# Token-mixer blocks of the sample half change places, and the tokens come back earlier by another DMA queue

## The diff under test

Round 2 swaps its sets: even blocks use the one in the tokens' place, odd ones the one in `reg`. Block 6 is then the last in the tokens' place, and the reload of the tokens is issued after block 6 instead of after block 7, by SyncE's queue instead of GpSimd's; its order is by feature pairs, both tiles in turn. The last piece of tile 3 waits for the gate matmuls of block 7, whose weights lie there. The first block waits for the norm of tile 3, and the second for block 7 of round 1; before it was the other way round. The plans of all engines are woven anew; each stream's own steps stay as they are, save 573 extra matmuls in place of 577 and 8 steps fewer on GpSimd.

```diff
@@ def before(r, c)
-    return (1, 7) if c == 0 else None if c == 1 else (2, c - 2)
+    return None if c == 0 else (1, 7) if c == 1 else (2, c - 2)
@@ PLAN
...
@@ def set_of(r, c)
-            return SETS[c % 4 if r == 0 else c % 3 if r == 1 else 4 + c % 2]
+            return SETS[c % 4 if r == 0 else c % 3 if r == 1 else 5 - c % 2]
@@ act_mixer
-                        if (r, c) == (2, 1):
+                        if (r, c) == (2, 0):
                             e.wait_ge(S["n_tm"], n_t(NK[(0, 0, 3)], 7))
@@ dve_front, xevict
                     if r == 2 and c < 2:
-                        e.wait_ge(S["pads"], 5)
+                        e.wait_ge(S["pads"], 4 + c)
@@ pool_late
             e.wait_ge(S["ms_ok"], 24)
-            for i in range(8):
-                tt, q = 2 + i // 4, i % 4
-                e.dma_start(out=x_fm[:, tt, 2 * q:2 * q + 2, :], in_=d_xin[tt][:, 2 * q:2 * q + 2, :]).then_inc(S["xq%d" % i], 16)
-                yield
             e.dma_start(out=wsT, in_=d_cm_w_s).then_inc(S["ws"], 16)
@@ sync_all
             e.dma_start(out=d_stout, in_=stfm[:].rearrange("p c s z -> p (c s z)")).then_inc(S["stout"], 16)
+
+            e.wait_ge(S["ms_ok"], n_c(2, 6))
+            for q in range(4):
+                for tt in (2, 3):
+                    if (tt, q) == (3, 3):
+                        e.wait_ge(S["yg_mm"], g_last(2, 7))
+                    e.dma_start(out=x_fm[:, tt, 2 * q:2 * q + 2, :], in_=d_xin[tt][:, 2 * q:2 * q + 2, :]).then_inc(S["xq%d" % (4 * tt - 8 + q)], 16)
             e.wait_ge(S["ms_ok"], 24)
```

More of the change, by code:

```diff
@@ L329 @@
     "pe": """
[L330 to L337, removed]
@@ L338 @@
-        F M F2 M3 F M F2 M2 F M F M F M F M F6 M3 F2 M15 F M F11 M F81 M F15 M F112 M F28
+        D Z28 D Z45 D Z22 D Z2 P Z6 D Z22 D Z22 D Z22 D Z8 D Z13 P7 M P M P3 M3 P M P M3 P M4 P7 M3 Z3 M Z3 M Z2 M P M4 D Z17 D Z16 P Z15 D Z6 M Z2 M Z3 M Z3
+        M Z3 M Z2 M Z3 M Z3 M3 D Z25 D Z23 D Z14 M Z18 D Z5 M Z5 P M3 D Z8 D F D F M D F M F D P8 M P M P D P D M P M D M P M3 P M2 P M P M F6 P F P M2 F P
+        M2 F P M2 Z34 M Z3 F Z3 M Z2 M P M P F5 P F Z7 F4 M3 F M2 Z9 M F2 D F M Z3 M F M2 Z2 F2 D F Z6 F M2 Z10 M Z3 M Z3 M Z3 M F3 D Z10 M Z2 D M Z14 F2 P
@@ new lines @@
+        Z9 F2 Z7 F7 Z23 P Z28 F8 P8 Z5 F P8 M2 P F4 Z5 F P F4 P F P F P M2 F P M2 F P M2 F P M2 F M2 F5 M F P M2 F M2 F P M2 F P M2 P M F3 P F P M2 F P M2 F
+        P M2 F M2 D F M2 F3 P F M2 P M2 F P M2 F P M2 F M2 F Z13 F2 D F M2 F M2 F P M2 F P M2 F P M2 P F3 D F M2 F P M2 F P M2 F P M2 F P M2 F P F2 D F P M F
+        M2 F M2 F M2 F M3 F2 D F3 M2 D F M2 F M2 F M2 F D F6 D F D F M6 F14 M10 F M F12 M3 F2 M2 F16 D F17 M F2 D F6 M2 F2 D F6 M3 F2 D F9 D M2 F2 D F3 D F5
+        D F D F5 D F5 M3 F2 D F6 M3 F2 D F6 M8 D F M3 F M F2 M3 F M F2 M3 F M F D F M3 F D M F2 M3 F2 M D F M F M2 F M D F M F M F5 M3 D F2 M15 F M F11 M F29
@@ L339 @@
+        M F21 M2 F8 M19 F M2 F M F M F M2 F M F M F M F M2 F M F2 M3 F M F2 M3 F M F2 M3 F2 M F M F M F5 M3 F2 M15 F M F11 M F81 M F13 M F114 M F28
     """,
     "act": """
-        S N7 M53 N M N3 M5 N M N M N M N M N M5 N M2 N M2 N2 M N2 M4 N M8 N M5 N M2 N M2 N M2 N6 M2 F M11 F M F M6 F M7 F M5 F2 M4 F M3 N2 M N2 M3 N M2 N2 M
-        N2 M N2 M N22 M N2 M N4 F V F V M2 F M2 V M2 F V M6 F M3 F M F M3 F M2 V M2 V M13 V M2 F V M6 F M3 F M2 F M2 V M2 F V M9 F M F M4 V M2 F V M7 F M3 F
-        M F M4 F M5 V M F M V M2 V M F V M2 F M4 F M26 F3 N F N F4 N F N F N F N2 F N23 F5 N7 F N2 F N3 F N F N M N3 F N3 F N2 F2 M3 F3 M2 F5 M3 F4 M3 F4 M3
@@ L344 @@
-        F3 M15 F2 M2 F4 N5 F N2 F N2 F N3 F N4 F N F N14 F N2 F N2 F N3 F N4 F N F N M N F N3 F N3 F N M18 F M F M2 F2 M2 F M F M F M6 N4 F N F N2 F N3 F N4
-        F N3 F N F N2 F N2 F N3 F N F18 N6 F N F N2 F N F35 N4 F N F5 N12
+        S N7 M55 N3 M N M3 N M N2 M2 N2 M N2 M N2 M26 N2 M N M3 N M2 N M N M3 N M N M2 N2 M N2 M N M4 F M4 F2 M F M10 F M4 F2 M4 F M4 N4 M2 N M2 N2 M N2 M N2
+        M N2 M N20 M N2 M N4 F V F V M2 F M2 V M2 F V M6 F M3 F M F M3 F M4 V M3 V M8 V M2 V M6 F M5 F M F M4 V M2 F V M6 F M4 F M2 F M4 F M4 V M2 V M3 F M F
@@ L346 @@
+        M2 F M4 F V M4 V M2 F M2 V M F M V M F M4 F M25 F N F7 N4 F N2 F N2 F N3 F N18 F5 N4 F N3 F N5 F N F N M N2 F N4 F N2 F2 M3 F3 M2 F5 M3 F4 M3 F4 M8 F
+        M2 F2 M10 F2 N4 F N F N2 F N3 F N5 F N2 F N F N2 F N2 F N3 F N6 F N F N2 F N2 F N5 F N2 F N M N F N2 F N2 F N3 F M18 F M F M2 F2 M2 F M2 F M6 N4 F N
+        F N2 F N3 F N5 F N2 F N F N2 F N2 F N3 F N F18 N9 F2 N F36 N4 F N F5 N12
     """,
     "dve": """
-        S N8 D2 N6 P7 M P3 M P5 M P M3 P M3 P M2 P M3 P4 M P M17 D M2 D M2 N2 M N4 M D2 N2 M4 P M5 P M P F3 P2 F2 P2 F P M F P2 M F P2 M P M2 N2 M N M N M N2
@@ L349 @@
[L349 to L356, removed]
+        S N8 D2 N6 P7 M P3 M P5 M P M3 P M3 P M2 P M3 P4 M P M20 D M N D N M N6 M P3 D P M P M D P M P M P M P M P M P M5 F4 P F P F M P M F P M F P M P M5 N
@@ new lines @@
+        M2 N P N P M N2 P N2 P N P M3 F M F2 M F2 M F M2 F M F M3 P2 F2 M4 F M F2 M F M F M F D M2 D M2 F3 N2 F N2 F N2 F N F N F M10 N2 F N2 F N2 F N2 F5 P
+        N2 P N4 P N2 P F3 P F P F P F2 P M F M F2 M2 F M F2 M P F2 M F M P F M2 P F3 M P M F P M F M F M P F M3 F2 M2 P F M F P F M F M2 F P F M2 F M F M F M
+        F M F M P F M F P M F M P M2 F M F2 M P F2 M P F M F M F M P F2 M3 F P F2 M F M F M F M2 F2 M F2 M F M F M F2 M2 F M F M F3 M F M F2 M D M D M2 F M6
+        F14 M10 F N2 F N F2 N F N2 F N F N F6 M2 F N F N M N2 M N F N F N F N F16 N3 F N2 F N F N2 F5 N2 F N2 F N F N3 F26 D F D F26 M8 F M6 F M4 F M2 F M3 F
@@ new lines @@
+        M5 F M2 F M3 F M5 F M2 F M3 F M5 F M2 F M3 F M F M4 F M2 F M4 F M4 F M2 F M3 F M F M2 F2 D F M3 D M2 F2 M15 F2 N2 F N F N F N F N2 F N F5 N2 F N F2 N
+        F N2 F N F N F18 N2 F N F2 N F2 N F N2 F N F5 N3 F N F2 N F N2 F N F3 M9 F M F M8 F M2 F M3 F M F M4 F M2 F M4 F M4 F M2 F M4 F M4 F M2 F M3 F M5 F
+        M2 F M3 F M F M4 F M2 F M3 F M F M2 F3 M5 F2 M15 F2 N2 F N F N F N F N2 F N F5 N2 F N F2 N F N2 F N F N F70 N8 F4 N3 F N F2 N F N2 F N F109 N3 F N F2
+        N F N F N F N F15 N F N F2 N F2 N13
@@ L357 @@
     """,
     "pool": """
-        S4 R8 L8 W6 K3 R6 K6 W R8 W2 R2 W9 R3 W R6 K4 R2 W2 R5 W8 K R2 K W2 R2 W R4 K W3 R4 K W3 R3 K W3 K R3 W3 R3 W4 R3 W R8 X8 W X5 W X W R2 W3 R2 W2 R15
-        W2 R5 W R9 W R3 W2 R3 W2 K R3 K R2 K2 R2 K R2 K R2 K2 R2 W8 R12 W8 K3 R2 K2 R2 K R K R K R2 W5 R24 X2 R2 X2 R2 X R2 X R6 X R2 X R2 X R2 X
+        S4 R8 L8 W6 K3 R6 K6 W R8 W2 R2 W10 R9 K4 R3 W2 R4 W8 K R2 K W2 R2 W R4 W2 K W R3 K R W3 K W R3 W4 R3 W K W2 R3 W2 R3 W R8 X6 W3 R2 W5 R17 W2 R5 W R9
+        W R3 W2 R3 W2 K3 R3 K2 R2 K R2 K R2 K R2 W8 R14 W8 K2 R2 K3 R2 K R K R K R2 W5 R24 X2 R2 X2 R2 X R2 X R6 X R2 X R2 X R2 X
```

## The computation

```python
def rglru_mixer(h, h0, w_in, conv_w, conv_b, ga_w, ga_b, gx_w, gx_b, lam, w_out):
    x, y = jnp.split(h @ w_in, 2, axis=-1)
    y = jax.nn.gelu(y)
    x = conv_centred(x, conv_w, conv_b)                  # width 4
    r, ig = sigmoid(xh @ ga_w + ga_b), sigmoid(xh @ gx_w + gx_b)   # 16 heads, two directions
    log_a = -LRU_C * r * softplus(-lam)
    a, bx = exp(log_a), sqrt(-expm1(2 * log_a)) * (ig * x)
    hf, hb = linear_scan(a[0], bx[0], forward), linear_scan(a[1], bx[1], backward)
    return ((hf + hb) * y) @ w_out

def layer(x):
    x = x + gate1 * mixer(modulate(rmsnorm(x)))
    h = modulate(rmsnorm(x))
    return x + gate2 * ((silu(h @ w_gate) * (h @ w_up)) @ w_down)
```

## Baseline

| | |
|---|---|
| Measured time, median (lowest of the runs) | 1523.35 us (1520.74) |
| Profiled execution, its time / span of the slowest core | 1520.41 / 1518.8 us |
| TensorE busy | 1457.6 us, 96% (61.2 us of the span not busy) |
| VectorE / ScalarE / GpSimd busy | 894.4 / 644.1 / 194.1 us |
| Extra matmuls (L547) | 577, 78.8 us busy, the last at 428.2 us |
| Chain that ended last | PE 84%, DMA 8%, issue 4%, ACT 2%, DVE 2% |
| Second load of the sample tokens | 8 transfers of 512 KB |

### Its profile

How to read it: one execution, slowest core, us unless ns; L and a number is a source line. 1 busy time by engine, 2 the same in 40 slices (tenths; PEclk the granted TensorE clock), 3 DMA queues, 4 the chain that set the end, 5 groups by cost and what they waited for, 6 DMA issues and landing times.

```text
span 1518.8 us, 22114 instructions; the slowest of 8 cores (1503.6 to 1518.8 us)
## 1 busy us (share of the span) xinstructions
PE 1457.6 (96%) x7197; PEld 683.8 (45%) x7197; DVE 894.4 (59%) x1304; ACT 644.1 (42%) x861; POOL 194.1 (13%) x353
## 2 busy tenths in 40 slices
PE   5987999999999899999999999999999999999997
PEld 4453545444444345344444444444444444444444
DVE  1687777756768646543329947629945435543446
ACT  2695887667777315450121126732035014201023
POOL 4201112112121210011101110011100000101000
PEclk9998999999999999999999999999999999999999
DMA  9996459457356894357455344341424436964303
GB/s 177 173 192 100 102 90 185 74 101 113 65 93 111 180 160 75 70 97 125 86 103 97 64 84 72 56 82 30 70 48 84 78 55 132 185 120 79 75 1 111
DMA packets 50063, 151.68 MB, mean 100 GB/s; under 512 B 5410, under 2 KB 11298, under 8 KB 49444
## 3 DMA queue, kind: packets, MB, share of 16 engines
q0 software_dynamic: 45184, 133.32, 50.8%
q1 hardware_dynamic: 4772, 16.96, 3.3%
HBM read 270.94 MB, written 8.42 MB: 184 GB/s over the span
## 4 chain that ended last, share of the span: by engine, by line
PE 84%; DMA 8%; issue 4%; ACT 2%; DVE 2%; POOL 0%; DVEq 0%; ACTq 0%; POOLq 0%
PE pb L864 37%; PE pb L879 18%; PE pb L729 5%; PE pb L799 4%; PE pb L779 4%; PE pb L615 3%; PE pb L547 2%; PE pb L682 2%; DMA ringF<-ffn_u 2%; DMA ringM<-lru_w_out 2%; PE pb L582 2%; PE pb L634 2%; PE pb L835 1%; DMA ringF<-modw 1%; PE pb L696 1%
## 5 line engine op out<-in xcount | busy, mean ns | idle before, releaser
L864 PE MATMUL pb<-h,ringF 128*128 128x512 bf16 x2624 | 585.0, 379 | 12.0 <-DMA ringF<-ffn_u 9.8
L864 PEld LDWEIGHTS pb<-h,ringF 128*128 128x128 bf16 x2624 | 254.4, 98 | 322.4 <-issue 21.1
L879 PE MATMUL pb<-FS,ringF 128*128 128x512 bf16 x1312 | 294.3, 381 | 0.0
L987 ACT ACTIVATE tff<-pb 128x512 f32<-128x512 f32 x176 | 104.8, 595 | 434.1 <-PE pb L864 427.5
L1393 DVE SCALAR_TENSOR_TENSOR tff<-tff,pb 128x512 f32<-128x512 f32 x176 | 120.6, 685 | 196.9 <-ACT tff L987 196.5
L1404 DVE SCALAR_TENSOR_TENSOR x_fm<-pb,modT,x_fm 128x512 f32<-128x512 f32 x200 | 149.0, 749 | 111.9 <-PE pb L879 110.1
L879 PEld LDWEIGHTS pb<-FS,ringF 128*128 128x128 bf16 x1312 | 127.6, 98 | 153.4 <-issue 5.2
L1397 DVE TENSOR_TENSOR FS<-tff,pb 128x512 bf16<-128x512 f32 x176 | 120.6, 685 | 74.8 <-PE pb L864 72.8
L938 ACT ACTIVATE h<-x_fm 128x1024 bf16<-128x1024 f32 x76 | 77.0, 1048 | 120.1 <-DVE x_fm L1300 78.6
L1155 DVE SCALAR_TENSOR_TENSOR tmpn<-x_fm,amod,rstd 128x512 f32<-128x512 f32 x120 | 86.6, 746 | 31.3 <-ACT rstd L950 26.6
L964 ACT ACTIVATE h<-tmpn,modT 128x512 bf16<-128x512 f32 x120 | 83.3, 718 | 36.7 <-DVE tmpn L1155 36.5
(11 more groups left out here) (205 smaller groups left out, 1484.1 us busy)
## 6 DMA issues: line engine op xcount, KB each, us to landing
ringF<-ffn_g POOLq DMA_DIRECT2D x45, 512.0 KB, 6.1
ringF<-ffn_u POOLq DMA_DIRECT2D x45, 512.0 KB, 6.8
ringF<-ffn_d POOLq DMA_DIRECT2D x36, 512.0 KB, 7.2
ringF<-modw POOLq DMA_DIRECT2D x34, 512.0 KB, 8.4
x_fm<-xin SPq DMA_DIRECT2D x4, 2048.0 KB, 13.5
yout<-x_fm SPq DMA_DIRECT2D x12, 512.0 KB, 3.8
ringM<-lru_in POOLq DMA_DIRECT2D x20, 256.0 KB, 5.7
ringF<-ffn_d POOLq DMA_DIRECT2D x12, 384.0 KB, 5.9
```

What stands on the lines that cost most here:

```text
L864: mm = e.matmul(banks[b], lhsT=wv[:, kc, u.j % 2 * 128:(u.j % 2 + 1) * 128], rhs=h[:, kc, tsl(u.tt)], start=(kc == 0), stop=(kc == KC - 1))
L879: mm = e.matmul(banks[b], lhsT=wv[:, jj, u.m % 2 * 128:(u.m % 2 + 1) * 128], rhs=FS[:, jj, tsl(u.tt % 2)], start=(jj == 0), stop=(jj == u. ...
L987: e.activation(out=tff[:, 1 + u.n % 3, :], in_=banks[u.use % 4], func=AF.Tanh, scale=0.5).then_inc(S["f_tanh"], 1)
```

## Expected

TensorE was taken to bound the kernel, busy 1457.6 of 1518.8 us, so only idle time could shrink: 1523.35 - 4.8 (named waits) - 1.5 (lower clock) gave about 1517 us, with a range of 1508 to 1526 us.

## Measured

Run time stayed within half a per cent, down by 0.43%.

The changed kernel took 1516.25 us, against 1523.35 us before: a ratio of 0.9957 with a 95% interval of 0.9944 to 0.9970, so it is faster by 0.4%.

What follows compares the result with a forecast made beforehand.

Steps and rivals of the forecast that it cites:

- The step that failed: Tokens' reload, 515.4 us before: would start near 492 us and end before the output projection, removing 4.8 and perhaps 1.5 us.
- 4.8 us of TensorE's waits: Near 520 to 560 us: 2.7 us for residual adds needing the tokens and 2.1 us for the projection's weights, both removed.
- 1.5 us of lower clock: Around the reload, granted clock at 0.91 in one stretch: perhaps 1.5 us of this loss would go.
- both waits: Output projection stretch: 2.7 us for residual adds and 2.1 us for the projection's weights, forecast to vanish.
- the way to the other side: Reload among streaming FFN weights, DMA share 0.70: more weight waits and late operands add some 8 us, about 1531 us.
- round 2's earlier start: Round 2 can begin before the last prompt block leaves `reg`; this moves work and hardly shortens it.
- the new fixed order: Meets late operands elsewhere; with a few more FFN weight waits, would add some 8 us.

## Looking back

### Why the time came out as forecast, and the reason for it did not

**The main cause.** The kernel became faster by 0.4% (1516.25 us against 1523.35 us, ratio 0.9957) because the plans of all engines were woven anew in the first 285 us, ahead of the blocks whose places were swapped. The old kernel with nothing but this early order took 1514.3 us, a ratio of 0.9945 to the old kernel. The changed kernel with the old early order took 1525.4 us, ratio 1.0007. The forecast, 1517 us, lay close to the 1516.25 us measured by luck: its reason was another, and the runs do not bear it out.

**The step that failed.** The prediction took 4.8 us of TensorE's waits from 500 to 560 us away, for the tokens and for the output projection's weights, and 1.5 us of lower clock, because the reload of the sample tokens would start near 492 us and be over before the output projection begins. The reload did start at 490.8 us, and both waits are gone. But it was not over by then: its last piece landed at 529.7 us, 38.9 us after its first issue instead of 19.2 us, while the projection began at 511.9 us. And the stretch did not get shorter. On average over the eight cores, TensorE was busy 79.8 of the 85 us from 480 to 565 us before, and 80.1 us after, with the granted clock now at 0.96 to 0.98 instead of 0.98 to 1.00. The waits were traded: on the slowest core for 2.3 us on the FFN's gate weights and 2.7 us on the eviction of a conditioning result. The first goes when the reload is left out; the second stays, so it is the new order's. By a count of the needed matmuls begun (0.216 us for 512 columns) against the clock, this stretch lost 5.2 us before and 6.2 us after, the same within the spread of such counts.

Two runs show the trade. With the new early order, the early reload and the old late order, the kernel took 1517.9 us (0.9986), worse than with the late reload and the old sets (0.9945). On its slowest core TensorE waited 6.2 us for the FFN's gate and up weights; over the eight cores it was busy 78.0 of the 85 us on average at a clock of 0.94 to 0.98, against 79.8 us at 0.98 to 1.00 with the late reload. So what the prediction named as the way to the other side, the reload in the stretch where the FFN's weights stream, did happen, and its waits were about as long as the 4.8 us and 1.5 us that the reload was to save. The new late order then gives that back by having the output projection ahead of FFN work, for which the tokens must be early: with it and the late reload the kernel took 1523.9 us (1.0001), with one wait of 6.7 us at the residual add. Early reload and new late order need each other, and together they earn nothing over the late reload and the old late order (0.9957 against 0.9945, with intervals that overlap).

The Trainium skill states, in "DMA: Bandwidth & Descriptors", section "Issuing engines are not separate DMA queues", that transfers started by ScalarE, SyncE or GpSimd run on the same 16 DMA engines and interleave there. The trace agrees: with the reload on SyncE's queue the DMA share from 500 to 540 us is 1.03, no more than from 520 to 540 us before, when GpSimd's queue had nearly all transfers, and the reload took twice as long to land.

**The estimate of the order's worth.** The prediction gave the new order no term in its sum. Of round 2's earlier start it said that it moves work and hardly shortens it, and it counted the new fixed order only as a risk, where it would meet late operands. The idle time that the order could shorten was in the profile before. From 100 to 150 us TensorE was busy 37.8 of 50 us on the slowest core, with waits of 12.1 us, most of them for ScalarE's h (the norm's output), for its rstd (the norm's scale) and for an eviction by VectorE:

```profile
PE pb L615 <- ACT h L964: 5.5, 2, 3.4
PE pb L547 <- ACT rstd L948: 3.4, 1, 3.4
PE pb L634 <- DVE reg L1196: 2.5, 1, 2.5
...
```

The granted clock was 0.86 in these 50 us. After, the waits there add up to 5.3 us and the clock is 1.00. Fewer extra matmuls are not the reason: from 93 to 147 us each core ran 98 of them before and 98 to 109 after.

**How the order did it.** This part is read from the traces; of its steps a run tried only the norm by itself. Between round 0 and round 1 the norm of prompt tile 1 feeds the first projection of round 1. Before, ScalarE on core 2 had scan work between the last steps of that norm, so TensorE waited chunk by chunk (start us, us, instruction, idle time before it):

```profile
128.15 0.71 ACT L964 ACTIVATE h<-tmpn,modT 128x512 bf16<-128x512 f32 x1
128.88 1.28 ACT L1048 ACT_TABLE_LOAD   x1
130.17 1.06 ACT L1048 ACTIVATE h<-h 128x1024 f32<-128x1024 f32 x1
131.13 1.04 ACT L1048 ACTIVATE FS<-FS 128x1024 f32<-128x1024 f32 x1
132.08 1.32 ACT L964 ACTIVATE h<-tmpn,modT 128x512 bf16<-128x512 f32 x2
```

TensorE on the same core:

```profile
129.00 0.58 PE L615 MATMUL pb<-h,x_fm 128*128 128x512 bf16 x1 [2.13 <-ACT h L964]
132.93 1.20 PE L615 MATMUL pb<-h,x_fm 128*128 128x512 bf16 x2 [3.34 <-ACT h L964]
133.92 3.62 PE L682 MATMUL pb<-h,x_fm 128*128 128x512 bf16 x8
```

After, on core 3, the norm's last two steps come first and the scan work behind them:

```profile
122.58 1.33 ACT L963 ACTIVATE h<-tmpn,modT 128x512 bf16<-128x512 f32 x2
123.81 1.52 ACT L1032 ACTIVATE h<-h,dcol 128x512 f32<-128x512 f32 x2
```

and TensorE runs the projection through and goes on with round 1:

```profile
123.05 1.89 PE L614 MATMUL pb<-h,x_fm 128*128 128x512 bf16 x8 [0.37 <-ACT FS L1023]
124.77 1.89 PE L681 MATMUL pb<-h,x_fm 128*128 128x512 bf16 x8
126.50 1.89 PE L614 MATMUL pb<-h,x_fm 128*128 128x512 bf16 x8
128.22 1.89 PE L681 MATMUL pb<-h,x_fm 128*128 128x512 bf16 x8
129.95 1.03 PE L633 MATMUL pb<-reg,MS 128*128 128x512 bf16 x4
130.91 0.40 PE L564 MATMUL pb<-ringF,condT 128*32 128x512 bf16 x4
...
137.08 0.40 PE L564 MATMUL pb<-ringF,condT 128*32 128x512 bf16 x4
```

Eight matmuls took 3.62 us behind the waits of before, and 1.89 us here: before they ran at half the clock, for the granted clock of that core is 0.50 from 132.9 to 138 us. The Trainium skill says in "TensorE: Matmul & The Clock Gate", Part 1, that the throttled state is the default and that activity releases it; the trace agrees, since on the slowest core the clock was at its lower level, 1.2 of 2.4 GHz (0.51 from 130 to 135 us), where TensorE had been busy for 4.1 of 10 us, and stayed at the upper one from 100 to 150 us in the new order.

The norm alone does not do it. The old kernel with only the norm's steps moved took 1520.9 us, where the old kernel took 1520.0 us beside it (1.0012). There h was whole at about 124 us, and TensorE then stood 3.8 us at a conditioning matmul, until its weights landed at 130.7 us, and 3.9 us at a convolution. In the changed kernel the conditioning matmul in that place of its stream starts at 137.08 us, with more of round 1 ahead of it and its weights there since 134.7 us. And VectorE evicts the projection's results for the convolutions ahead of its scan work:

```profile
125.04 0.69 DVE L1195 CAST reg<-pb 128x512 bf16<-128x512 f32 x1 [0.88 <-PE pb L614]
128.50 0.69 DVE L1195 CAST reg<-pb 128x512 bf16<-128x512 f32 x1 [2.76 <-PE pb L614]
```

With the norm alone moved, the scan stood ahead of these evictions, at 135.3 and 141.1 us. That the gain needs both, and how it divides between them, was not tried by a run.

**What was given back.** By the count, the changed kernel was 9.5 us ahead near 147 us and 5.3 us ahead near 308 us. In between, its slowest core waited 4.5 us for the FFN's down weights and 3.9 us for its up weights, where the slowest core before had waited 2.7 us for up weights and 2.1 us for conditioning weights: by these waits, TensorE came earlier than the weights did. From there to the end the lead shrank to 3.1 us in the profiled executions, which are only 2 us apart in time, where the medians are 7 us apart. With the old late part in place of the new one the lead was 3.9 us at the end, and the ratio 0.9945 instead of 0.9957. So the swap, the reload and the late order together earned nothing, and a cost of about a thousandth isn't clear of noise.

**The range.** It held the time, 1508 to 1526 us, by luck: the two errors, a gain taken where none was and a gain left out where one was, were of about the same size.

### What to carry to other kernels

When a change comes with a new order of the steps, cut it in two and time each half: here the half without the change's purpose had the whole gain. Before a wait is counted as a gain, ask which transfers the moved one will share the DMA engines with; the wait may come back under another name. And look for idle time together with a fallen clock in the trace of before: here eight matmuls behind two such waits took 3.62 us instead of 1.89 us, on top of the waits.

### What the runs showed that was not expected

- An order can depend on a transfer. With the new early order and the late reload, the old late order gave a ratio of 0.9945, and the new late order, with the sets swapped, 1.0001: about 0.56% for an order that expects data which isn't there yet.
- Leaving out a reload of 4 MB, so that the residual add reads stale tokens, changed the time by a thousandth (0.9946 against 0.9957), though with the reload the DMA share in its stretch is 1.03.
- The gain goes with fifty microseconds: TensorE's busy time from 100 to 150 us was 37 to 40 us in the kernel before, in the changed kernel with the old early order (1.0007) and in the old one with the norm alone moved (1.0012), and about 44 us, at the full clock, in every kernel that was faster. It is not enough, since the kernel with the reload put back had it too and lost the gain at 500 us.
